# Six more places for high halves of weights, and finer pieces at the second and third norm of a decoder layer

**Profiler page.** The page is one execution under the profiler, slowest core; times in us unless marked ns, Lnnn a source line. Parts: engine busy times, 40 slices in busy tenths (PEclk is TensorE's granted clock), DMA queues, the critical chain, the costliest instruction groups (busy, mean ns, idle before and its releaser), DMA issues.

```text
span 495.5 us, 6225 instructions; the slowest of 8 cores (494.0 to 495.5 us)
## 1 busy us (share of the span) xinstructions
PE 483.9 (98%) x2366; PEld 396.9 (80%) x2366; DVE 362.0 (73%) x427; ACT 279.4 (56%) x358; POOL 24.6 (5%) x14
## 2 busy tenths in 40 slices
PE   8999999999999999999999999999999899999994
PEld 6788888888888888888888798898887688888883
DVE  2759973378555544938869889899558899889896
ACT  3645122368443354725667775658547577679671
POOL 0000000000000000210111900000000000000000
PEclk9999999999999999999999999999999999999998
DMA  8999401288567298810110999999979999999901
GB/s 212 321 329 299 130 0 44 85 265 257 199 193 204 92 275 261 265 70 2 42 44 0 270 326 313 323 331 314 332 259 290 331 335 331 296 334 333 321 13 42
DMA packets 30413, 107.57 MB, mean 217 GB/s; under 512 B 3504, under 2 KB 3888, under 8 KB 30384
## 3 DMA queue, kind: packets, MB, share of 16 engines
q1 hardware_dynamic: 30096, 106.66, 67.7%
q10 hardware_dynamic: 288, 0.52, 0.4%
HBM read 106.64 MB, written 0.52 MB: 216 GB/s over the span
## 4 chain that ended last, share of the span: by engine, by line
PE 89%; DVE 6%; DMA 2%; issue 1%; ACT 1%; SPq 0%; ACTq 0%; DVEq 0%
PE ps L478 86%; PE ps L521 3%; DMA raw_first<-windowT 2%; DVE lo_first L1143 2%; DVE stats L1390 1%; DVE lo_gates L1143 0%; ACT w_hi L923 0%; DVE x L1403 0%; DVE mq L1403 0%; DVE mq L1398 0%; DVE x L1398 0%; DVE mq L1387 0%; DVE x L1387 0%; DVE mix_sb L1369 0%; DVE mix L1361 0%
## 5 line engine op out<-in xcount | busy, mean ns | idle before, releaser
L1143 DVE TENSOR_TENSOR lo_first<-raw_first,w_hi 128x1024 fp32r<-128x1024 f32 (+1 forms) x103 | 122.4, 1231 | 28.8 <-ACT w_hi L923 28.7
L923 ACT ACTIVATE w_hi<-raw_first 128x1024 fp32r<-128x1024 f32 (+1 forms) x109 | 108.6, 1046 | 23.6 <-PE ps L478 14.2
L478 PE MATMUL ps<-w_hi,x_hi 128*128 128x512 f32 x208 | 70.4, 396 | 1.0 <-ACT x_hi L923 1.0
L478 PE MATMUL ps<-w_hi,x_lo 128*128 128x512 f32 x208 | 70.4, 396 | 0.0
L478 PE MATMUL ps<-lo_first,x_hi 128*128 128x512 f32 x174 | 58.8, 396 | 0.0
L478 PEld LDWEIGHTS ps<-w_hi,x_hi 128*128 128x128 f32 x208 | 39.0, 188 | 10.8 <-ACT x_hi L923 1.8
L478 PE MATMUL ps<-w_hi,tb_hi 128*128 128x512 f32 x120 | 45.6, 402 | 1.1 <-DVE lo_first L1143 1.1
L478 PEld LDWEIGHTS ps<-w_hi,x_lo 128*128 128x128 f32 x208 | 39.1, 188 | 9.4
L478 PE MATMUL ps<-w_hi,tb_lo 128*128 128x512 f32 x120 | 44.8, 395 | 0.0
L478 PEld LDWEIGHTS ps<-lo_first,x_hi 128*128 128x128 f32 x174 | 32.8, 188 | 7.6
L1143 DVE TENSOR_TENSOR lo_mem<-raw_mem,w_hi 128x1024 fp32r<-128x1024 f32 x24 | 27.9, 1219 | 1.0 <-ACT w_hi L923 1.0
(11 more groups left out here) (244 smaller groups left out, 1013.9 us busy)
## 6 DMA issues: line engine op xcount, KB each, us to landing
raw_first<-stream SPq DMA_DIRECT2D x101, 512.0 KB, 9.2
raw_mem<-stream SPq DMA_DIRECT2D x24, 512.0 KB, 18.4
raw_gates<-stream SPq DMA_DIRECT2D x19, 512.0 KB, 16.2
raw_heads<-stream SPq DMA_DIRECT2D x16, 512.0 KB, 19.0
raw_window<-stream SPq DMA_DIRECT2D x15, 512.0 KB, 16.8
raw_first<-tokens SPq DMA_DIRECT2D x8, 512.0 KB, 6.2
raw_first<-windowT SPq DMA_DIRECT2D x5, 512.0 KB, 13.5
ln_gain<-rows SPq DMA_DIRECT2D x3, 512.0 KB, 18.3
```

The lines of the kernel that those rows point to most:

```text
L478: return pe.matmul(out, l, r, start=start, stop=stop, skip_group_check=True)
L923: act.activation(parts(i)[0], raw_as_parts(i), ACT.Copy).then_inc(hi_done, 1)
L1143: dve.tensor_tensor(lo, raw_as_parts(i), f32(hi), ALU.subtract).then_inc(lo_done, 1)
```

**Starting point.**

| what | value |
|---|---|
| time, median of 2 | 497.67 us (496.73 to 498.61) |
| profiled execution, its own time | 497.25 us |
| its span, slowest of 8 cores | 495.5 us (494.0 to 495.5) |
| TensorE busy (matmul) | 483.9 us, 98% |
| VectorE, ScalarE busy | 362.0 us, 279.4 us |
| read from HBM | 106.64 MB, 216 GB/s over the span |
| chain that ended last | TensorE 89%, VectorE 6%, DMA 2% |

**Reference program.**

```python
xa = memory_cross_attention(x, mem, w_q, w_kv, w_o)   # 4 heads, 256 memory rows
x = layer_norm(ALPHA * x + xa, ln2_g, ln2_b)
f = x @ w_ffn_in                                       # 1024 -> 2 * 2816
ff = (silu(f[..., :2816]) * f[..., 2816:]) @ w_ffn_out
x = layer_norm(ALPHA * x + ff, ln3_g, ln3_b)
```

**Patch.** High halves get six places besides the ring: two on `gated` and `sbq`, and one each on `mix_sb`, `prob`, `mo` and `x1`, each from the item on at which that buffer is dead. The program computes for each item the place and its last user. The splits are asked for further ahead (up to 8 chunks in the gated network). The second and third norm take the product in a half and two quarters and normalise by quarters; `x2` is turned in quarters; the output projection of the attention and the down projection write three banks, and their last three chunks go bank by bank. The first four chunks of the gated network do their high-by-high products first. `keep_warm` has 8 and 1 products in place of 14 and 4.

```diff
-RING, LEAD = 6, 4
+RING, LEAD, LEAD_FFN = 6, 4, 8
+HI_SPARE = 2
+ON_MIX, ON_PROB, ON_MO, ON_X1 = range(RING + HI_SPARE, RING + HI_SPARE + 4)
+HI_FREED = {AT["ret_o", 6]: range(RING, RING + HI_SPARE), AT["mem_q", 4]: (ON_MIX,), AT["mem_o", 5]: (ON_PROB,),
+            AT["ffn_in0", 3]: (ON_MO,), AT["ffn_in0", 7]: (ON_X1,)}
+for i in RING_ITEMS:
+    order = [*HI_FREED.get(i, ()), *order]
+    slot = order.pop(0)
+    order.append(slot)
+    HI_SLOT[i], HI_BEFORE[i] = slot, last_user.get(slot)
+    last_user[slot] = i
...
-WARM_START, WARM_NORM, WARM_TURN = 18, 14, 4
+WARM_START, WARM_NORM, WARM_TURN = 18, 8, 1
...
+PIECES = (half(0), quarter(2), quarter(3))
+MEM_O_BANKS, DOWN_BANKS = (2, 3, 7), (6, 7, 5)
...
+            def onto_pieces(banks, l_hi, l_lo, hi, lo, start):
+                for b, cols in zip(banks, PIECES):
+                    x = triple(ps[:, b, 0:cols.stop - cols.start], l_hi, l_lo, hi[:, cols], lo[:, cols], start, False)
+                return x
...
+            def finish_pieces(banks, terms):
+                for n, (b, cols) in enumerate(zip(banks, PIECES)):
+                    for l_hi, l_lo, name, k in terms:
+                        hi, lo = chunk_hi(name, k), chunk_lo(name, k)
+                        x = triple(ps[:, b, 0:cols.stop - cols.start], l_hi, l_lo, hi[:, cols], lo[:, cols], False,
+                                   k == terms[-1][3])
...
+                    if n < 2:
+                        x.then_inc((first_half, third_quarter)[n], 1)
...
-            project("mem_o", range(6, KT), 2, ta_hi, ta_lo, first_bank_first=2)
+            finish_pieces(MEM_O_BANKS, [(ta_hi[:, k, :], ta_lo[:, k, :], "mem_o", k) for k in range(KT - 3, KT)])
...
+            turn_x2(0)
+            keep_warm(WARM_TURN, 0, ta_hi[:, 0, :], ta_hi[:, 0:4, :])
+            turn_x2(1)
...
-            up(0, range(group_chunks(0)))
+            for c in first:
+                hi = chunk_hi("ffn_in0", c)
+                pe.wait_ge(turn_hi, TURN_AT["x2", c // 2])
+                for h in range(2):
+                    mm(ps[:, h, :], tb_hi[:, c, :], hi[:, half(h)], start=c == 0)
+            for c in first:
+                hi, lo = parts(AT["ffn_in0", c])
+                wait_turn("x2", c // 2)
+                for h in range(2):
+                    x = mm(ps[:, h, :], tb_lo[:, c, :], hi[:, half(h)])
+                chunk_lo("ffn_in0", c)
+                for h in range(2):
+                    x = mm(ps[:, h, :], tb_hi[:, c, :], lo[:, half(h)])
+                x.then_inc(ring_used, 1)
+                if c < 2:
+                    turn_x2(c + 2)
+            up(0, range(4, group_chunks(0)))
...
-            hi_to(lead("mem_q", KT - 1))
+            hi_to(lead("mem_q", KT - 1, 7))
...
-            lo_to(lead("mem_v", 1))
+            lo_to(lead("mem_v", 1, 8))
             turn_low("mem_q", 0)
             turn_low("mem_q", 1)
-            lo_to(lead("mem_v", KT - HALVED - 1, HALVED + 1))
+            lo_to(AT["mem_o", 3])
             for n in range(2):
                 dve.wait_ge(ms_ready, n + 1)
...
-            lo_to(AT["mem_o", KT - 1] + 1)
-            norm(1, 2, ("mem_o", KT - 1), x1, x2)
-            turn_low("x2", 0)
-            lo_to(AT["ffn_in0", 2])
-            turn_low("x2", 1)
+            lo_to(AT["ffn_in0", 3])
+            norm_by_quarters(1, MEM_O_BANKS, ("mem_o", KT - 1), x1, x2)
+            turn_low("x2", 2)
+            lo_to(AT["ffn_in0", 6])
+            turn_low("x2", 3)
```

More of the change, by code:

```diff
@@ L151, with lead @@
     last_user[slot] = i
-def lead(name, k, ahead=LEAD):
+HI_SPARE = 2
+ON_MIX, ON_PROB, ON_MO, ON_X1 = range(RING + HI_SPARE, RING + HI_SPARE + 4)
+HI_FREED = {AT["ret_o", 6]: range(RING, RING + HI_SPARE), AT["mem_q", 4]: (ON_MIX,), AT["mem_o", 5]: (ON_PROB,),
+            AT["ffn_in0", 3]: (ON_MO,), AT["ffn_in0", 7]: (ON_X1,)}
+HI_SLOT, HI_BEFORE = {}, {}
+order, last_user = [*range(RING)], {}
+for i in RING_ITEMS:
[4 more added lines that the diff above has]
+    last_user[slot] = i
+def lead(name, k, ahead=None):
+    if ahead is None:
+        ahead = LEAD_FFN if name.startswith("ffn") else LEAD
     r = RING_AT[AT[name, k]] + ahead
@@ L167 @@
     TURNS += [(name, 0), (name, 1)]
-TURNS += [("mem_out", h) for h in range(MEM_HEADS)] + [("x2", 0), ("x2", 1)]
+TURNS += [("mem_out", h) for h in range(MEM_HEADS)] + [("x2", n) for n in range(4)]
 TURNS += [("hidden", j) for j in range(FFN_GROUPS)]
@@ L189, in half, with quarter @@
     return slice(hf * HALF, (hf + 1) * HALF)
+def quarter(n):
+    return slice(n * HALF // 2, (n + 1) * HALF // 2)
+PIECES = (half(0), quarter(2), quarter(3))
+MEM_O_BANKS, DOWN_BANKS = (2, 3, 7), (6, 7, 5)
 def tile(t):
@@ L215, in layer_program @@
         w_hi = sb(ctx, "w_hi", [P, RING, D], F32R)
-        gated = sb(ctx, "gated", [P, D])
-        sbq_hi, sbq_lo = pair(ctx, "sbq", [P, HALF])
+        with ExitStack() as st:
+            gated = sb(st, "gated", [P, D])
+            sbq_hi, sbq_lo = pair(st, "sbq", [P, HALF])
+        hi_spare = sb(ctx, "hi_spare", [P, HI_SPARE, D], F32R)
         ident = sb(ctx, "ident", [P, P])
@@ L272, in layer_program @@
         x0 = sb(ctx, "x0", [P, D])
-        mix, mix_sb = sb(ctx, "mix", [P, D]), sb(ctx, "mix_sb", [P, D])
+        mix = sb(ctx, "mix", [P, D])
+        with ExitStack() as st:
+            mix_sb = sb(st, "mix_sb", [P, D])
+        hi_mix = sb(ctx, "hi_mix", [P, D], F32R)
         ln_gain, ln_bias = sb(ctx, "ln_gain", [P, D]), sb(ctx, "ln_bias", [P, D])
@@ L282, in layer_program @@
         raw_heads, lo_heads = slots("heads", RAW_HEADS)
+        with ExitStack() as st:
+            hi_late = sb(st, "hi_late", [P, 4, D], F32R)
         x1, mq, prob, mo = (sb(ctx, n, [P, D]) for n in ("x1", "mq", "prob", "mo"))
@@ L317, in layer_program @@
         h_silu, h_done, first_half = sem("h_silu"), sem("h_done"), sem("first_half")
+        third_quarter = sem("third_quarter")
         dve_done = sem("dve_done")
@@ L344, in parts @@
                 return tuple(t[:, 4 * k:4 * k + 4, :].rearrange("p k t -> p (k t)") for t in (memT_hi, memT_lo))
-            return w_hi[:, RING_AT[i] % RING, 0:width(i)], raw_lo(i)
+            s = HI_SLOT[i]
+            if s < RING:
+                return w_hi[:, s, 0:width(i)], raw_lo(i)
+            if s < ON_MIX:
+                return hi_spare[:, s - RING, :], raw_lo(i)
+            if s == ON_MIX:
+                return hi_mix[:], raw_lo(i)
+            return hi_late[:, {ON_PROB: 2, ON_MO: 3, ON_X1: 0}[s], :], raw_lo(i)
         def raw_as_parts(i):
@@ L394, in turn_parts @@
                 return tuple(t[:, 2 * n:2 * n + 2, :] for t in (ta_hi, ta_lo))
+            if name == "x2":
+                return tuple(t[:, 2 * n:2 * n + 2, :] for t in (tb_hi, tb_lo))
             both = (ta_hi, ta_lo) if name in ("mix", "mem_q") else (tb_hi, tb_lo)
@@ L399, in turn_bank @@
             b = {"ret_q": 6, "ret_k": 7, "sb_q": 4, "w": 4 + n % 4, "ret": 3 - n, "mix": 2 + n, "x1": 2 + n,
-                 "hidden": 4 + n % 2, "mem_out": 6 + n % 2}.get(name, 6 + n)
-            return ps[:, b, 0:P * (group_tiles(n) if name == "hidden" else 2 if name == "mem_out" else 4)]
+                 "hidden": 4, "mem_out": 6, "x2": 4 + n}.get(name, 6 + n)
+            return ps[:, b, 0:P * (group_tiles(n) if name == "hidden" else 2 if name in ("mem_out", "x2") else 4)]
         def turn_source(name, n):
@@ L465, in _ @@
                 load_to(begin)
-                sp.wait_ge(ln_done, 2 * ln)
+                sp.wait_ge(ln_done, (2, 6)[ln - 1])
                 for n, to in enumerate((ln_gain, ln_bias)):
@@ L470, in _ @@
             for hf in range(2):
-                sp.wait_ge(ln_done, 4 + hf + 1)
+                sp.wait_ge(ln_done, 6 + 2 * (hf + 1))
                 sp.dma_start(out[:, half(hf)], mq[:, half(hf)]).then_inc(out_stored, 16)
@@ L516, in project, with project_pieces @@
                             x.then_inc(first_half, 1)
+            def onto_pieces(banks, l_hi, l_lo, hi, lo, start):
+                for b, cols in zip(banks, PIECES):
+                    x = triple(ps[:, b, 0:cols.stop - cols.start], l_hi, l_lo, hi[:, cols], lo[:, cols], start, False)
+                return x
+            def project_pieces(name, ks, banks, l_hi, l_lo):
+                for k in ks:
+                    hi, lo = chunk_hi(name, k), chunk_lo(name, k)
+                    onto_pieces(banks, l_hi[:, k, :], l_lo[:, k, :], hi, lo, k == 0).then_inc(ring_used, 1)
+            def finish_pieces(banks, terms):
+                for n, (b, cols) in enumerate(zip(banks, PIECES)):
+                    for l_hi, l_lo, name, k in terms:
+                        hi, lo = chunk_hi(name, k), chunk_lo(name, k)
+                        x = triple(ps[:, b, 0:cols.stop - cols.start], l_hi, l_lo, hi[:, cols], lo[:, cols], False,
+                                   k == terms[-1][3])
+                        if n == 2:
+                            x.then_inc(ring_used, 1)
+                    if n < 2:
```

(124 more changed lines are left out.)

**After the run.** New time over old: 0.9935, so faster.

The changed kernel takes 494.49 us (median) against 497.52 us for the kernel before, a ratio of 0.9935 with a 95% interval of 0.9925 to 0.9945: 3.0 us less, faster by under 2%. A second comparison gave 0.9930 (0.9917 to 0.9943). The profiled execution took 494.13 us, and its span is 492.3 us against 495.5 us.

The account below looks back on a forecast made before the run. TensorE bounds the kernel apart from two holes behind the memory attention; 4.2 us won there, less 0.4 and 0.3, plus about 0.5 at the end, half given back: 3.7 us, so 494.0 us, range 491.4 to 497.0.

Parts of the forecast that it names:

- The two holes at the second norm: Behind the memory attention: earlier splits end TensorE's waits for output chunks and norm, first gated-network product near 389.0, 4.2 us earlier.
- What is given back behind it: Start of the gated network: two quarter turns between products cost 0.4 us, splits that only just keep up 0.3 us.
- The end of the kernel: Third norm: statistics close about 0.5 us earlier, of which normalising gives back half.
- four shorter normalising steps: Third norm, behind the statistics: they give back half of the about 0.5 us won there.
- Smaller products: Products on TensorE: narrower ones cost nothing, two of 256 columns starting 0.12 us apart against 0.22 us for 512.
- The loads: Gated network: loads run at full share but stop before 477 us, so an earlier start meets no new bound.
- The way to be slower: Added splits ahead of softmax maximum and x2's last turn hold TensorE, 7.3 us in all, about 501.3 us.

**Why the prediction came out as it did.**

The prediction was 494.0 us, range 491.4 to 497.0, faster but under 2%. Measured: 494.49 us against 497.52, ratio 0.9935 (0.9925 to 0.9945). The main cause, shown by doing one part alone, is the six extra places for high halves together with the earlier splits that they allow. Alone they measured 0.9952 (0.9936 to 0.9968), and in the trace they take 2.69 us of the 3.07 us that the whole change wins between the turn of the last attended head and VectorE's end. The finer pieces of norms, turns and products alone made the kernel slower, 1.0041 (1.0025 to 1.0057); on top of the places they bring 0.4 us by the trace and by the median span of the cores (492.05 to 491.6 us). By the slowest core's time it may be up to 1.1 us (0.9952 against the 0.9930 of the changed kernel's second comparison), with overlapping intervals. The places and the new positions of the splits were moved together and not tried apart.

**The two holes at the second norm.** The prediction said that the memory splits move into idle time, the first half goes to the norm near 383.3, statistics close near 386.6 and the first product comes near 389.0 in place of 393.21, 4.2 us. Measured 383.32, 386.40 and 389.19, and 3.98 us counted from the last head's turn (4.23 us if the product's own start, 388.94, is taken). This step held. With the places alone the first product came 11.16 us behind that turn, before 13.39, with everything 9.41: 2.23 us by the places, 1.75 by the pieces.

**What is given back behind it.** The prediction put 0.4 us for two turns between products and 0.3 us for splits that just keep up. Measured: two turns of 0.22 us and one wait of 0.25 us, for which the profile names no releaser, so that a late split caused it is likely and not shown. The way from the first product to the first hidden turn (the turn of the first group's result) grew from 17.11 to 17.62 us, or 17.87 us from the product's own start. The size held.

**The end of the kernel: the step that failed.** The prediction had the last statistics close 0.5 us earlier and let four shorter normalising steps give back half of that, for a net gain of some 0.2 us. Measured was a net loss of 0.39 us: the statistics closed 0.37 us earlier, counted from the first hidden turn (79.59 us before, 79.22 us after), and the normalising grew by 0.76 us, from 3.06 to 3.82 us.

The normalising is the term that was mis-sized. Four quarters in place of two halves are four instructions more, and 0.25 us allows 0.06 us for each; but a step of 256 columns takes 0.48 us against 0.75 us for one of 512. With those steps put back into halves, VectorE took 3.06 us again, and the median span of the cores fell by 0.7 us to 490.9 us; the kernel then took 493.75 us, a ratio of 0.9929 (0.9916 to 0.9942), so the slowest core's time alone does not show the gain. That one term makes most of the difference between the 3.7 us forecast and the 3.1 us in the trace.

Up to the statistics the pieces won next to nothing either: with the places alone the way took 79.28 us, so they bring 0.06 us. The third norm's first step came 0.33 us earlier with them (76.21 us behind the first hidden turn with the places alone, 75.88 us with everything), and from there to the closed statistics VectorE needed 3.34 us in place of 3.07, as it had three instructions more (two for statistics, one sum).

The Trainium skill, page "VectorE: DVE Perf Modes", section on the TRN2 errata, says that VectorE pays a fixed cost for every instruction on SBUF operands, so that many small tiles pay it many times. The trace agrees: twice 0.48 less 0.75 leaves 0.21 us for each added instruction here.

**Smaller products.** That they cost nothing held against the kernel before: in the changed kernel the wide and narrow products of one projection chunk took 1.40 us, as the wide ones alone did, and a group of the gated network 16.78 us against 16.80. Against the places alone it did not quite hold: there a group took 16.71 us, so with the pieces each group is 0.07 us longer, on all eight cores alike. Over the groups that is 0.34 us, half of what the shorter last piece wins (3.54 us in place of 4.20).

**The loads.** That the earlier start meets no new bound held: DMA was at a share of 1.01 between 411 and 428 us in both kernels and TensorE busy for 17.00 of 17.00 us.

**The way to be slower.** Added splits ahead of the softmax maximum did not hold TensorE: the second maximum starts at 358.20 us in both traces. Behind x2's last turn TensorE waited 0.25 us, not 3.7. The price of a late split was real, though, in the kernel with the pieces but without the places, where TensorE waited for split after split and the first hidden turn came 1.1 us later than before.

**What the prediction did not see.** It gave the products that nobody reads, which fill the norm's wait, no part. With the places alone, 8 and 1 of them in place of 14 and 4 cost 0.6 us (495.44 against 494.81 us, on two chips and with overlapping intervals of the ratio). With 8 and 1, TensorE idled 1.59 us, and in eight of nine executions one to three cores show the lower mean clock of 0.992 that a fall behind that idle time leaves; with 14 and 4 it idled 0.23 us, and no core of six executions shows it. In the changed kernel, with 8 and 1, the pieces cut the longest idle time to 0.6 us, and the clock stayed at 1.00 on all eight cores of the profiled execution. The prediction gave no reason for that, so here it came out by luck. The new order of the first four chunks, which the prediction counted into the early start, was worth some 0.2 us when undone at a lower clock.

**What to carry to other kernels.**

When an engine that is not the bottleneck holds the bound one at a stage's border, look for idle time of that engine ahead of the border and for the buffer that keeps it from working there; dead buffers as extra places, with the earlier splits, brought most of this change, 2.7 of 3.1 us in the trace. Cutting a serial tail into pieces paid here where another engine starts on the first piece: at the second norm TensorE did, and with the places in hand the pieces won 1.75 us there; at the third only the store did, and the added instructions cost more than they gave. Price a halved instruction from a row of that width, not as half.

**What the runs showed of the hardware.**

TensorE's clock can fall behind short idle times: after 1.59 and 0.56 us of idling, with four transposes and one product between, the granted clock of one core was 0.52 for the next 2.4 us, the lower of its two levels (1.2 GHz), products came 0.42 us apart in place of 0.23, and 72 of them took 18.51 us in place of 16.98. Another core with the same two idle times in the same execution kept 1.00; what decides between them is open. With 14 and 4 products in the same wait, and idle times of 0.23 us at most, no core fell. The Trainium skill, page "TensorE: Matmul & The Clock Gate", Part 1, says that the array drops to 1.2 GHz when it has been idle; the stretch at 0.52 agrees with that level.

One chip granted 0.81, between the two levels, in a stretch with a DMA share of 0.99 (445 to 464 us) and 0.94 once the loads had stopped (484 to 498 us), with TensorE busy throughout both, and the kernel before took 520.22 us there against 497.1 to 497.5 on others. The same page of the Trainium skill, in the same part, tells of a 13/16 clock when three or more cores of a die run dense products. The 0.81 agrees with it, but on the other chips all eight cores ran the same products at 1.00.
